# A hybrid decoder step on one core: eight 32-bit products of a weight piece ahead of its sixteen 16-bit products

## The chip, the cores and the metric

The kernel runs on one core of a Trainium2 chip. The metric is the device time of one execution in microseconds (us); the time of a kernel is the median of its runs.

## The reference, cut to what matters

One inference step of a two-layer decoder trunk for 320 tokens: a prompt of 256 and eight samples of 8. The first layer mixes tokens with a state-space model, the second with sparse attention; both have a gated feed-forward part with a short convolution. All arithmetic is float32. The dense products, which the change is about, are these:

```python
out = g * jax.nn.sigmoid(g @ w_glu + b_glu)        # 1024 x 1024
kv = (h @ w_kv)                                    # 1024 x 1536
proj = h @ w_qg                                    # 1024 x 1024, and the gates
o.reshape(bsz, nq, N_HEADS * HEAD_DIM) @ w_o       # 1024 x 1024
up = h @ w_up                                      # 1024 x 5632, in each layer
out = (jax.nn.silu(g) * a) @ w_down                # 2816 x 1024, in each layer
```

## The kernel before

Activations lie with features on the 128 partitions and the 320 tokens along the free axis. A dense matrix is cut into weight tiles of 128 x 128. One column of tiles (8 deep for a contraction of 1024, 22 deep for the down projection of 2816) gives 128 output features and is summed in one PSUM bank.

To keep float32 accuracy, each tile takes three products of 128 x 128 weights by 128 x 320 activations, all summed into the same bank:

- the weights rounded to a short 32-bit form (`wr`) by the rounded activations (line 493),
- what the rounding of the weights left (`lo`, 16 bits) by the upper halves of the rounded activations (line 494),
- the upper halves of the weights, read out of the ring in place (`ring_hi`), by what the rounding of the activations left (line 497).

Weights come from HBM in chunks of up to 2 MB into a ring of three slots (`chunk`, line 393); the SyncE queue loads chunk n when the last column that used chunk n - 3 is done. A chunk is worked up in pieces of eight tiles (`piece_list`, line 370; the last piece of a 22-tile column has six). ScalarE writes the rounded weights of a piece into one of three buffers and posts `hi_ready` (`high_parts`, line 984); VectorE then subtracts them from the weights to make `lo` and posts `lo_ready` (`low_parts`, line 1493). TensorE posts `lo_used` with the line 494 product of a piece's last tile, and ScalarE and VectorE wait for that before they write the same buffer again, three pieces later. Both engines do this in between the work that takes results out of PSUM, the convolution and the gating, in an order written out by hand.

TensorE's order is written out by hand too. `dense` (line 529) runs glu, kv, q and o (columns of 8) and down (columns of 22); `ffn` (line 573) runs up and calls `dense` for down. In columns of 8 the first three columns of a stage (and of each up) are interleaved, since the activations come one by one; all others go tile by tile. The first down column waits for each activation tile. Every tile is one call of `product` (line 483): it waits for `lo_ready` at a piece's first tile and issues the three products. In all there are 1344 tiles: glu, q and o 64 each, kv 96, up 352 twice, down 176 twice.

Of the kernel before, what the change touches and what calls it, by code (L numbers as in the profile page):

```python
# [16 lines left out]
P = 128  # L17
D, SEQ, DB, DS, PAST, PAGE = 1024, 256, 8, 8, 1024, 128
NH, KVH, GQA, HD = 16, 4, 4, 64
T = SEQ + DB * DS  # L20
NB = 1 + DB
KT = D // P
# [12 lines left out]
SPLIT, PIECE = 3, 8  # L35
SKEW = 2
RING = 3
# [14 lines left out]
def build_step(nc, dram):  # L52
# [8 lines left out]
    with ctx:  # L61
        sems = {}

        def S(name):
            if name not in sems:
                sems[name] = ctx.enter_context(nc.semaphore(name))
            return sems[name]
# [26 lines left out]
        def parts(v, v_low, n):  # L94


            return v.rearrange("p (k t) -> p k t", k=n), halves(v, n), low(v_low, n)
# [3 lines left out]
        ring_hi = ring.rearrange("p s n -> p (s n)").bitcast(BF16).rearrange("p (s n e) -> p s n e", s=RING, e=2)[:, :, :, 1]  # L101

        wr = rounded[:, AR + N_H:].rearrange("p (s n) -> p s n", s=SPLIT)
        lo_sb = sb("lo", SPLIT * PIECE * P // 2)[:, :]
        lo = lo_sb.bitcast(BF16).rearrange("p (s n) -> p s n", s=SPLIT)
# [22 lines left out]
        PS = ctx.enter_context(nc.psum_tensor("PS", [P, 8, 512], F32))  # L128
# [94 lines left out]
        hb = parts(hr, carve(KT * T // 2), KT)  # L223
# [59 lines left out]
        for u in range(units):  # L283
            n = 2 if u in (5, 9, 13) else 1
# [85 lines left out]
        pieces, piece_list = {}, []  # L370
# [109 lines left out]

        @block.tensor
        def _(pe):
            def product(out, name, tile, src, k, start, stop):


                n, first = place[name], tile - tile % PIECE
                p = pieces[name, first]
                if tile == first:
                    pe.wait_ge(S("lo_ready"), p + 1)
                at = P * (tile - first)  # L490
                xr, xh, xl = src
                w = ring_hi[:, n % RING, P * tile:P * tile + P]
                pe.matmul(out, wr[:, p % SPLIT, at:at + P], xr[:, k, :], start=start, stop=False)  # L493
                mm = pe.matmul(out, lo[:, p % SPLIT, at:at + P], xh[:, k, :], start=False, stop=False)  # L494
                if tile - first == piece_list[p][2] - 1:
                    mm.then_inc(S("lo_used"), 1)
                return pe.matmul(out, w, xl[:, k, :], start=False, stop=stop)  # L497

            def modulation(j):

# [28 lines left out]
            def dense(tag, chunks, kt, src, per, banks, ev, ready, norm=None, beside=None, ahead_of_sum=None):  # L529


                m = 0
                if kt == KT:
                    for step in range(KT + 2 * SKEW):
                        for i in range(3):
                            k = step - SKEW * i
                            if not 0 <= k < KT:
                                continue
                            if i == 0:
                                pe.wait_ge(S(ready[0]), ready[1] + k + 1)  # L540
                            mm = product(PS[:, banks[i], 0:T], chunks[0], KT * i + k, src, k, k == 0, k == KT - 1)
                            if k == KT - 1:
                                mm.then_inc(S(f"{tag}_mm"), 1)
                    for i in range(2):
                        if beside is not None:
                            beside(i)
                for name in chunks:
                    for i in range(per):
                        if kt == KT and m < 3:
                            m += 1  # L550
                            continue
                        if m >= len(banks):
                            pe.wait_ge(S(ev), m - len(banks) + 1)
                        for k in range(kt):
                            if m == 0:
                                pe.wait_ge(S(ready[0]), ready[1] + k + 1)
                            mm = product(PS[:, banks[m % len(banks)], 0:T], name, kt * i + k, src, k, k == 0, k == kt - 1)
                        mm.then_inc(S(f"{tag}_mm"), 1)
                        if beside is not None and m >= 1:
                            beside(m - 1)  # L560
                        m += 1
                if ahead_of_sum is not None:
                    modulation(ahead_of_sum)
                if norm is not None:
                    pe.wait_ge(S("sq_added"), (KT - 2) * nth_dense[norm])
                    pe.matmul(PS[:, 7, 0:T], C["ones"], h[:, 0, :], start=True, stop=False)
                    pe.wait_ge(S("sq"), KT * nth_norm[norm])
                    pe.matmul(PS[:, 7, 0:T], C["ones"], h[:, KT - 1, :], start=False, stop=True).then_inc(S("sum"), 1)

            def split_of(r):  # L570
                return "h_lo", KT * (nth_split[r] - 1)

            def ffn(l):
                ready = split_of((2, 7)[l])
                for step in range(KT + 2 * SKEW):
                    for i in range(3):
                        k = step - SKEW * i
                        if not 0 <= k < KT:
                            continue
                        if i == 0:  # L580
                            pe.wait_ge(S(ready[0]), ready[1] + k + 1)
                        mm = product(PS[:, i, 0:T], f"up{l}_0", KT * i + k, hb, k, k == 0, k == KT - 1)
                        if i == 1 and k == KT - 1:
                            mm.then_inc(S(f"up{l}_mm"), 1)
                for j in range(1, FT):
                    if j >= 3:
                        pe.wait_ge(S(f"up_ev{l}"), 2 * (j - 2))
                    if l == 0 and j == 2:
                        pe.wait_ge(S("mod_wide"), 7)
                    for a in range(1 if j == 1 else 0, 2):  # L590
                        for k in range(KT):
                            mm = product(PS[:, 2 * (j % 3) + a, 0:T], f"up{l}_{j // 2}", 16 * (j % 2) + KT * a + k, hb, k, k == 0, k == KT - 1)
                    mm.then_inc(S(f"up{l}_mm"), 1)
                dense(f"down{l}", [f"down{l}_{j}" for j in range(8)], FT, U, 1, down_banks, f"down{l}_ev", (f"u_lo{l}", 0), norm=(3, 8)[l])

# [7 lines left out]
            for q in range(16):  # L603
                e, f = q // 8, q % 8
                mm = pe.transpose(PS[:, q // 4, P * (q % 4):P * (q % 4) + P],
                                  BX[:, e, 4 * f:4 * f + 4, :].rearrange("p s c -> p (s c)"), ident)
# [93 lines left out]


            dense("glu", ["glu0", "glu1"], KT, gb, 4, (0, 1, 2, 3), "glu_ev", ("g_lo", 0), norm=1, ahead_of_sum=25)
            modulation(26)
            sums(2)
            modulation(27)
            ffn(0)


# [13 lines left out]
            for e in range(2):  # L722

                for hd in range(KVH):
                    for par in range(2):
                        hp = hd % 2
                        mm = pe.matmul(PS[64 * par:64 * par + 64, e, P * hd:P * hd + P], ident[:, 64 * hp:64 * hp + 64],
                                       KV[:, 2 * e + hd // 2, par:SEQ:2], start=True, stop=True)
                mm.then_inc(S("pair_mm"), 1)
            for e in range(2):  # L730
                pe.wait_ge(S("pair_ev"), e + 1)
                for l in range(16):
                    mm = pe.matmul(PS[:, 2 + e, 0:KVH * NCP], pw[:, e, l, :], XP[:, KVH * e:KVH * e + KVH, l:l + 8 * (NCP - 1) + 1:8],
                                   start=(l == 0), stop=(l == 15))
# [3 lines left out]
            for hp in range(2):  # L738
                mm = pe.matmul(PS[64 * hp:64 * hp + 64, 6, 0:2 * NCP], w2[:, 0, :], hp_[:, 0, hp:4:2, :], start=True, stop=True)
            mm.then_inc(S("pkc_mm"), 1)  # L740
            for hd in range(KVH):
                mm = pe.matmul(PS[0:NCP, 7, HD * hd:HD * hd + HD], hp_[:, 1, hd, :], w2[:, 1, :], start=True, stop=True)
# [4 lines left out]
            for n in range(2):  # L747
                for sl in range(2):
                    for hh in range(2):
                        at = 256 * sl + P * hh  # L750
                        mm = pe.transpose(PS[:, n, at:at + P], KV[:, (6, 10)[sl] + hh, P * n:P * n + P], ident)
                mm.then_inc(S("vt_mm"), 1)
            for sl in range(2):
                for hh in range(2):
                    mm = pe.matmul(PS[64 * sl:64 * sl + 64, 2, P * hh:P * hh + P], KV[:, (6, 10)[sl] + hh, SEQ:T], ident,
                                   start=True, stop=True)
# [6 lines left out]
            for k in range(KT):  # L763
                mm = pe.matmul(PS[0:3 * NH, 7, 0:DB * DS], wg[:, k, :], wk[:, k, SEQ:T], start=(k == 0), stop=(k == KT - 1))
            mm.then_inc(S("gate_mm"), 1)
            for qt in range(2):
                at = 64 + 3 * NH * qt
                for k in range(KT):
                    mm = pe.matmul(PS[:, 7, at:at + 3 * NH], wk[:, k, P * qt:P * qt + P], wg[:, k, :], start=(k == 0), stop=(k == KT - 1))
# [9 lines left out]
            for br in range(3):  # L779
                mm = pe.matmul(PS[:, 6, 64 * br:64 * br + 64], C["gate_spread"][0:3 * NH, P * br:P * br + P], gf[0:3 * NH, :],  # L780
                               start=True, stop=True)
# [1355 lines left out]
```

## Time and profile before

| | us |
|---|---|
| median of 3 runs | 1187.11 |
| lowest and highest run | 1184.83, 1187.62 |
| span of the profiled execution | 1183.7 |
| TensorE busy with matmuls | 1073.0 |
| VectorE busy | 813.5 |
| ScalarE busy | 559.0 |

The span runs from the first to the last instruction of one profiled execution; that execution's total is not recorded, and the median stands 3.4 us above the span. Busy times are unions: overlapping matmuls count once. A weight load and a matmul are two instructions, on two rows of the trace (PEld and PE), and a matmul's record overlaps the next one's.

In order of time the execution is: tables, the state-space mixer and the modulation (to 287 us), glu (to 322), up and down of the first layer (345 to 580), kv (600 to 646), q (667 to 699), attention (to 877), o (882 to 913), up and down of the second layer (934 to 1170).

### The profile page before, as it was taken

Reading aid. Unit: us, or ns where it says so; the run is one execution under the profiler, and the core shown is the slowest. Engines: PE = TensorE matmul, PEld = TensorE weight load, DVE = VectorE, ACT = ScalarE, POOL = GpSimd, SP = SyncE. Lnnn points to the kernel's source line nnn. Section 1 sums busy time; section 2 is a strip of 40 time slices with the busy share of each in tenths; the row PEclk is TensorE's granted clock in tenths of the full one; section 3 lists DMA queues with packets and bytes.
Section 4 is the critical chain, followed back from the end, with each engine's and each line's share of the span. In section 5 each row is a group of like instructions: output and inputs, shape, how many; then the busy total and the mean of one; then the engine's idle time right before and its main releaser. Section 6 shows DMA issues by size and latency. Waiting matters only on the chain.

```text
span 1183.7 us, 19329 instructions
## 1 busy us (share of the span) xinstructions
PE 1073.0 (91%) x6916; PEld 707.1 (60%) x6916; DVE 813.5 (69%) x1310; ACT 559.0 (47%) x1145; POOL 246.9 (21%) x392
## 2 busy tenths in 40 slices
PE   4789999998979999999879997889989699999995
PEld 1456566664636666666546864546666466666663
DVE  6897886988578777744573568864554687777434
ACT  3222112122657666654452426854446476666542
POOL 3275554550001121100010122014400021111000
PEclk9699989999989999999889997989989799999998
DMA  8866868877733343334602530037883033343331
GB/s 356 319 214 212 311 230 300 300 262 287 280 126 143 143 143 143 104 142 154 232 24 100 206 102 18 2 89 248 272 300 105 38 142 143 143 149 119 143 139 45
DMA packets 52530, 205.03 MB, mean 173 GB/s; under 512 B 7250, under 2 KB 36050, under 8 KB 41810
## 3 DMA queue, kind: packets, MB, share of 16 engines
q1 hardware_dynamic: 49362, 195.40, 45.6%
q0 software_dynamic: 3072, 8.39, 2.3%
q8 instruction: 55, 0.90, 0.3%
q14 instruction: 41, 0.34, 0.1%
HBM read 199.39 MB, written 4.38 MB: 172 GB/s over the span
## 4 chain that ended last, share of the span: by engine, by line
PE 74%; DVE 14%; ACT 4%; DMA 3%; issue 2%; SPq 2%; DVEq 0%; ACTq 0%
PE PS L494 17%; PE PS L493 16%; PE PS L497 14%; PE PS L654 8%; DVE space L1456 5%; PE PS L510 3%; PE PS L892 3%; DVE wk_sb L1456 3%; PE PS L683 2%; PE PS L521 2%; DVE rinv L1460 1%; PE PS L845 1%; PE PS L636 1%; PE PS L859 1%; PE PS L809 1%
## 5 line engine op out<-in xcount | busy, mean ns | idle before, releaser
L493 PE MATMUL PS<-space_rounded 128*128 128x320 f32 x1344 | 567.0, 422 | 27.6 <-DVE space L1456 20.8
L494 PE MATMUL PS<-space_rounded,lo 128*128 128x320 bf16 x1344 | 428.1, 319 | 0.0
L497 PE MATMUL PS<-space,ring 128*128 128x320 bf16 x1344 | 402.9, 300 | 0.0
L1456 DVE TENSOR_TENSOR lo<-ring,space_rounded 128x1024 bf16<-128x1024 f32 (+1 forms) x172 | 205.8, 1200 | 216.8 <-ACT space_rounded L994 215.1
L493 PEld LDWEIGHTS PS<-space_rounded 128*128 128x128 f32 x1344 | 255.6, 190 | 95.7 <-DVE space L1456 26.3
L994 ACT ACTIVATE space_rounded<-ring 128x1024 fp32r<-128x1024 f32 (+1 forms) x172 | 176.6, 1032 | 225.8 <-PE PS L494 221.7
L494 PEld LDWEIGHTS PS<-space_rounded,lo 128*128 128x128 bf16 x1344 | 129.9, 97 | 126.1 <-issue 4.1
L497 PEld LDWEIGHTS PS<-space,ring 128*128 128x128 bf16 x1344 | 135.6, 101 | 0.0
L654 PE MATMUL PS<-space 128*128 128x256 f32 x512 | 114.9, 383 | 0.0
L654 PEld LDWEIGHTS PS<-space 128*128 128x128 f32 x512 | 96.1, 190 | 27.9 <-issue 15.5
L1559 DVE SCALAR_TENSOR_TENSOR space<-space,vec_sb 128x336 f32<-128x336 f32 x176 | 91.7, 566 | 1.9 <-ACT space L1036 0.6
L1384 POOL COPY conv_rows<-space 128x4 f32<-128x4 f32 x44 | 30.1, 685 | 277.0 <-ACT space L1028 277.0
L510 PE MATMUL PS<-ring,silc 128*32 128x512 f32 x416 | 61.2, 682 | 13.4 <-DMA ring<-w_mod 9.8
L1456 DVE TENSOR_TENSOR space<-space 128x256 f32<-128x256 f32 (+6 forms) x196 | 64.7, 349 | 11.8 <-ACT space L1064 6.1
L1036 ACT ACTIVATE space<-space,vec_sb 128x336 f32<-128x336 f32 x88 | 54.0, 661 | 1.5
L1314 POOL DMA_DIRECT2D ring<-pool_k x32 | 23.0, 720 | 147.1 <-issue 147.1
L1234 ACT ACTIVATE space<-PS 128x512 f32<-128x512 f32 (+1 forms) x56 | 31.5, 589 | 39.6 <-PE PS L845 19.9
L521 PE MATMUL PS<-space,consts_sb 128*128 128x320 f32 x64 | 27.0, 595 | 24.7 <-ACT space L941 24.7
L1746 DVE TENSOR_TENSOR_SCAN space<-space 128x1280 f32<-128x1280 f32 x16 | 48.8, 3048 | 0.6
L892 PE MATMUL PS<-ring,space 128*128 128x256 f32 x192 | 46.1, 383 | 2.5 <-ACT space L1234 1.4
L1456 DVE TENSOR_TENSOR space<-PS,consts_sb 128x8 f32<-128x8 f32 (+5 forms) x69 | 27.1, 408 | 28.0 <-PE PS L716 18.0
L1357 POOL TENSOR_TENSOR space<-space 128x512 f32<-128x512 f32 x32 | 33.8, 1055 | 35.9 <-DVE space L1456 20.0
(225 smaller groups left out, 1366.4 us busy)
## 6 DMA issues: line engine op xcount, KB each, us to landing
ring<-w_mod SPq DMA_DIRECT2D x22, 2048.0 KB, 8.6
ring<-w_up SPq DMA_DIRECT2D x22, 2048.0 KB, 8.1
ring<-w_down SPq DMA_DIRECT2D x16, 1408.0 KB, 6.1
space<-pool_cmp SPq DMA_DIRECT2D x128, 128.0 KB, 2.9
ring<-w_mod_kv SPq DMA_DIRECT2D x4, 2048.0 KB, 10.4
ring<-w_kv SPq DMA_DIRECT2D x3, 2048.0 KB, 8.4
ring<-w_glu SPq DMA_DIRECT2D x2, 2048.0 KB, 7.9
space<-w_mod SPq DMA_DIRECT2D x2, 2048.0 KB, 16.8
```

The costliest lines, as they stand in the source:

```text
L493: pe.matmul(out, wr[:, p % SPLIT, at:at + P], xr[:, k, :], start=start, stop=False)
L494: mm = pe.matmul(out, lo[:, p % SPLIT, at:at + P], xh[:, k, :], start=False, stop=False)
L497: return pe.matmul(out, w, xl[:, k, :], start=False, stop=stop)
L510: mm = pe.matmul(PS[32 * g:32 * g + 32, 5, :], silc[:, 2 * (j % 4) + k, :], w[:, k, g, :], start=(j % 4 == 0 and k == 0), stop=(j % 4 == 3 ...
L521: mm = pe.matmul(PS[:, 7, 0:T], C["ones"], h[:, k, :], start=(k == 0), stop=(k == KT - 1))
L654: mm = pe.matmul(PS[:, 6, at:at + 256], w1[:, l, :], pages_of[:, :, l % 8, :], start=(l % 8 == 0), stop=(l % 8 == 7))
L892: mm = pe.matmul(PS[:, 7, 0:256], ops[c][0], ops[c][1], start=(c == 0), stop=(c == len(ops) - 1))
L994: act.activation(wr[:, p % SPLIT, 0:P * tiles], ring[:, n % RING, c:c + P * tiles], ACT.Copy).then_inc(S("hi_ready"), 1)
L1036: act.activation(CV[:, s, a, :], e[:, a, 0:CW], ACT.Identity, bias=conv_b[:, l, m:m + 1], scale=conv_w[:, l, m, 0:1]).then_inc(S(f"conv0_{ ...
L1456: return dve.tensor_tensor(out, a, b, op)
L1559: post(dve.scalar_tensor_tensor(out=CV[:, s, a, :], in0=XE[:, s, a, k:k + CW], scalar=conv_w[:, l, m, k:k + 1], in1=CV[:, s, a, :], op0=AL ...
L1746: post(dve.tensor_tensor_scan(zf, decay, zf, 0.0, ALU.mult, ALU.add), "scanned")
```

## The change

`product` is split into `high_product` (the 32-bit product, which waits for `hi_ready` at a piece's first tile) and `low_products` (the two 16-bit ones, which wait for `lo_ready`). A new helper, `column`, goes through a column piece by piece: the 32-bit products of all tiles of the piece, then the pairs of 16-bit products. All columns use it but the first three of each stage of 8-tile columns and the first of each down, which still go through `product`. What is summed into a bank is the same, in another order. Nothing changes on the other engines.

```diff
-            def product(out, name, tile, src, k, start, stop):
+            def high_product(out, name, tile, src, k, start):
+                p = pieces[name, tile - tile % PIECE]
+                if tile % PIECE == 0:
+                    pe.wait_ge(S("hi_ready"), p + 1)
+                at = P * (tile % PIECE)
+                pe.matmul(out, wr[:, p % SPLIT, at:at + P], src[0][:, k, :], start=start, stop=False)
+
+            def low_products(out, name, tile, src, k, stop):
                 n, first = place[name], tile - tile % PIECE
                 p = pieces[name, first]
                 if tile == first:
                     pe.wait_ge(S("lo_ready"), p + 1)
                 at = P * (tile - first)
-                xr, xh, xl = src
-                w = ring_hi[:, n % RING, P * tile:P * tile + P]
-                pe.matmul(out, wr[:, p % SPLIT, at:at + P], xr[:, k, :], start=start, stop=False)
-                mm = pe.matmul(out, lo[:, p % SPLIT, at:at + P], xh[:, k, :], start=False, stop=False)
+                mm = pe.matmul(out, lo[:, p % SPLIT, at:at + P], src[1][:, k, :], start=False, stop=False)
                 if tile - first == piece_list[p][2] - 1:
                     mm.then_inc(S("lo_used"), 1)
-                return pe.matmul(out, w, xl[:, k, :], start=False, stop=stop)
+                return pe.matmul(out, ring_hi[:, n % RING, P * tile:P * tile + P], src[2][:, k, :], start=False, stop=stop)
+
+            def product(out, name, tile, src, k, start, stop):
+                high_product(out, name, tile, src, k, start)
+                return low_products(out, name, tile, src, k, stop)
+
+            def column(out, name, tile, src, kt):
+                for first in range(0, kt, PIECE):
+                    ks = range(first, min(first + PIECE, kt))
+                    for k in ks:
+                        high_product(out, name, tile + k, src, k, k == 0)
+                    for k in ks:
+                        mm = low_products(out, name, tile + k, src, k, k == kt - 1)
+                return mm
@@ dense
-                        for k in range(kt):
-                            if m == 0:
+                        out = PS[:, banks[m % len(banks)], 0:T]
+                        if m == 0:
+                            for k in range(kt):
                                 pe.wait_ge(S(ready[0]), ready[1] + k + 1)
-                            mm = product(PS[:, banks[m % len(banks)], 0:T], name, kt * i + k, src, k, k == 0, k == kt - 1)
+                                mm = product(out, name, kt * i + k, src, k, k == 0, k == kt - 1)
+                        else:
+                            mm = column(out, name, kt * i, src, kt)
@@ ffn
-                        for k in range(KT):
-                            mm = product(PS[:, 2 * (j % 3) + a, 0:T], f"up{l}_{j // 2}", 16 * (j % 2) + KT * a + k, hb, k, k == 0, k == KT - 1)
+                        mm = column(PS[:, 2 * (j % 3) + a, 0:T], f"up{l}_{j // 2}", 16 * (j % 2) + KT * a, hb, KT)
```

## Rows read from the trace of the kernel before

**Rows 1.** The page's part 1: busy us (share of the span) and instructions.

```profile
PE 1073.0 (91%) x6916; PEld 707.1 (60%) x6916; DVE 813.5 (69%) x1310; ACT 559.0 (47%) x1145; POOL 246.9 (21%) x392
```

**Rows 2.** Windows view: stretch, its length, each engine's busy time, clock, DMA share, GB/s.

```profile
core 0: us, PE busy (x) PEld busy (x) DVE busy (x) ACT busy (x) POOL busy (x), PEclk, DMA share, GB/s
350.00:500.00 150.00, 150.00 (x1025) 103.24 (x1023) 115.49 (x191) 98.91 (x169) 28.07 (x63) 1.00 0.37 132
512.00:577.00 65.00, 64.92 (x442) 44.68 (x442) 25.73 (x27) 28.29 (x41) 0.00 (x0) 1.00 0.52 187
942.00:1092.00 150.00, 150.00 (x1025) 103.18 (x1025) 115.28 (x186) 98.92 (x168) 27.67 (x63) 1.00 0.37 132
```

**Rows 3.** Groups by line, 350 to 500 us: busy, mean ns | idle before, releaser.

```profile
L493 PE MATMUL PS<-space_rounded 128*128 128x320 f32 x342 | 142.6, 417 | 0.0
...
L1456 DVE TENSOR_TENSOR lo<-ring,space_rounded 128x1024 bf16<-128x1024 f32 x42 | 51.5, 1225 | 32.8 <-ACT space_rounded L994 32.2
L994 ACT ACTIVATE space_rounded<-ring 128x1024 fp32r<-128x1024 f32 x43 | 45.2, 1050 | 49.8 <-PE PS L494 49.8
```

**Rows 4.** Chain of waits in the up stage: start us, us, what.

```profile
397.55 0.15 PE PS L493
397.69 0.16 PE PS L494
397.85 0.14 PE PS L497
```

**Rows 5.** Timeline of the matmuls in the up stage: start us, us, instruction.

```profile
400.36 0.42 PE L493 MATMUL PS<-space_rounded 128*128 128x320 f32 x1
400.62 0.32 PE L494 MATMUL PS<-space_rounded,lo 128*128 128x320 bf16 x1
400.77 0.30 PE L497 MATMUL PS<-space,ring 128*128 128x320 bf16 x1
400.80 0.42 PE L493 MATMUL PS<-space_rounded 128*128 128x320 f32 x1
```

**Rows 6.** A stretch of glu at half clock: chain of waits, then the windows view.

```profile
295.14 0.27 PE PS L493
295.41 0.29 PE PS L494
295.70 0.27 PE PS L497
...
294.20:297.20 3.00, 3.00 (x12) 1.78 (x13) 2.83 (x8) 0.00 (x0) 0.00 (x0) 0.50 0.99 422
```

**Rows 7.** Timeline of the weight loads beside rows 5.

```profile
400.33 0.19 PEld L493 LDWEIGHTS PS<-space_rounded 128*128 128x128 f32 x1
400.61 0.10 PEld L494 LDWEIGHTS PS<-space_rounded,lo 128*128 128x128 bf16 x1
400.63 0.10 PEld L497 LDWEIGHTS PS<-space,ring 128*128 128x128 bf16 x1
```

**Rows 8.** Timeline of 32-bit weight loads around 655 us (products of 60 columns).

```profile
654.88 0.64 PEld L733 LDWEIGHTS PS<-space,ring 128*128 128x128 f32 x5
```

**Rows 9.** Timeline around a rotation product in q: matmuls, then a weight load.

```profile
686.38 0.70 PE L716 MATMUL PS<-wk_sb,consts_sb 128*128 128x320 f32 x2
686.67 0.55 PE L493 MATMUL PS<-space_rounded 128*128 128x320 f32 x1
...
686.65 0.19 PEld L493 LDWEIGHTS PS<-space_rounded 128*128 128x128 f32 x1
```

**Rows 10.** Chain of waits at the end of glu.

```profile
308.52 9.76 DMA ring<-w_up
...
320.58 1.05 ACT space_rounded L994
```

**Rows 11.** The wait instructions of line 489: count, ns min/median/max.

```profile
L489 PEldq EVENT_SEMAPHORE  x79: 51/51/51, 286.9 to 1157.4; - x79
```

**Rows 12.** TensorE's waits: for whom, us in total, times, longest.

```profile
PE PS L493 <- DVE space L1456: 20.8, 4, 7.1
...
PE PS L493 <- DVE lo L1456: 6.6, 4, 4.1
```

## The prediction

> **What bounds the kernel now.** I read the page's busy shares first: TensorE is busy 91% of the span [rows 1]. That is a mean over unlike stages, so the stretches that the change touches are read one by one in the windows view. At the full clock (1.00, 2.4 GHz), in the up stage of a feed-forward layer (350 to 500 us) TensorE is busy 150.00 of 150.00 us, VectorE 115.49, ScalarE 98.91, the DMA engines 0.37; in the down stage (512 to 577 us) TensorE 64.92 of 65, ScalarE 28.29, VectorE 25.73, DMA 0.52 [rows 2]. The second layer's up window reads the same within 0.3 us. So there the products themselves set the time, and only what one product costs counts. The groups of the up window add that L493 had no idle time ahead of it, while the two engines that make the weight pieces spend their waits on TensorE (ScalarE) and on ScalarE (VectorE) [rows 3].
>
> Next, what does one product cost? I call the rounded 32-bit product of L493 r, and the 16-bit ones of L494 and L497 h and l. 1025 products in 150 us are 146.3 ns each, 439 ns a tile of three [rows 2]. The chain of waits, which goes from end to end, splits it: r 0.15, h 0.16, l 0.14 us [rows 4]. Start plus duration in the timeline gives the ends 400.78 (r), 400.94 (h), 401.07 (l), 401.22 (r): steps of 0.16, 0.13 and 0.15 [rows 5]. Within that rounding I take r after l 146, h after r 158, l after h 136 ns, 440 in all. At half clock an l takes 0.27 us [rows 6], so 0.135 is what 320 columns cost at the full clock when nothing is in the way; r at half clock takes 0.27 too, so r streams as fast as l, but h still takes 0.02 more (0.29). A tile therefore holds 440 - 3 x 136 = 32 ns that belong to no stream: 22 ahead of h and 10 ahead of r.
>
> The weight loads show where these come from. The load of h begins at 400.61, and h ends at 400.94, 330 ns later; the r in front ended at 400.78, and as a record runs on some 0.16 us past its columns (l: 0.30 - 0.136), r's columns ended at about 400.62, where that load begins. The load of r begins at 400.33, as the l in front starts (400.33 by its period of 0.44), and r ends 450 ns later [rows 5, 7]. So a load of h waits for the r in front, and a load of r, which is recorded at 0.19 us against 0.10 for the 16-bit ones, is just too long for one product of 136.
>
> **The change part by part.** It reorders TensorE's instructions alone: no product, load, DMA or instruction of another engine is added or taken away. In columns that go through the new helper, eight r (six in the last piece of a 22-tile column) come first, then the h and l pairs. The first three columns of each 8-tile stage and of each up stage (24 tiles, six times) and the first column of each down stage (22 tiles, twice) keep the order r, h, l. What is reordered: glu 5 columns of 8, kv 9, q 5, o 5, up 41 twice, so 106; and 14 down columns of 22 (pieces of 8, 8 and 6): 848 + 308 = 1156 of the 1344 tiles.
>
> Per piece of eight the transitions become l-r once, r-r seven times, r-h once, h-l eight times and l-h seven times. Three are in the trace: 146, 158 and 136. Two are not.
>
> l-h: both loads are the 0.10 us kind, and the load of l begins 20 ns after that of h, well before h's columns [rows 7]. That is the nearest row: 136. From above it is 158, if h's 22 ns belong to h whatever stands in front. Under 136 it cannot be, since the columns take that long.
>
> r-r: no two r stand together in the trace. From below 136, the columns again. The two nearest rows are loads of the same size and recorded length. In L733 such loads follow each other at (0.64 - 0.19) / 4 = 112 ns [rows 8], less than 136, so they would hide. In L716 a load of r begins at 686.65 inside a 32-bit product that ends at 687.08, and that r ends at 687.22, 0.14 us after it, with no extra [rows 9]: a load of r can run beside a 32-bit stream. If it begins only when the columns in front begin, as behind l, it shows 10 ns: 146. I take 140, between 136 and 146. The far bound is that the load of r waits for the r in front as h's load does: h's load began 170 ns before r's end (400.61 against 400.78), and a load of r needs 450 ns to its product's end, so r-r would be 450 - 170 = 280 ns [rows 5, 7]. That is the second rival.
>
> The sum for a piece of eight: 146 + 7 x 140 + 158 + 15 x 136 = 3324 against 8 x 440 = 3520: 196 ns less (224 with 136, 154 with 146). For a column of 22: 3 x 146 + 19 x 140 + 3 x 158 + 41 x 136 = 9148 against 9680: 532 less (608, 418).
>
> Which of this is on the path? Up and down run end to end on TensorE [rows 2]; in kv, q and o the chain of waits is the same r, h, l. Not glu: behind its fourth column the chain leaves TensorE for the load of w_up, 9.76 us, and a ScalarE piece made from it at 320.58 [rows 10]. The ring slot of that load is freed by that fourth column, so it starts one column's gain earlier, 0.2 us, and the other four columns' gain is lost. So 101 x 0.196 + 0.2 + 14 x 0.532 = 19.8 + 0.2 + 7.4 = 27.4 us (31.3 with 136; 21.6 with 146).
>
> The waits. Each piece now has two: hi_ready ahead of the first r, lo_ready ahead of the first h, eight r later. Behind the hi_ready wait stand the piece's r; ScalarE posts it before VectorE can make lo at all, so it is never later than the wait it replaces. Behind the lo_ready wait stand the h and l, which got about 1.1 us more room. A semaphore instruction takes 51 ns of the sequencer [rows 11]; TensorE shows no idle time at the 42 pieces of the up window [rows 3], so it is hidden by products already issued. Uncovered, 172 more would cost 172 x 0.051 = 8.8 us. L493's waits for lo, 6.6 us in four, and for activations, 20.8 in four, lie at stage starts [rows 12], which keep their order: I take nothing for them. lo_used is still posted by the h of the last tile, one product from the end of the piece, so ScalarE's and VectorE's buffers come free as before; ring slots come free with the last l.
>
> What is next in line? A pair of up columns goes from 7.04 to about 6.65 us; VectorE's share of it is 115.49 / 150 x 7.04 = 5.4 us, ScalarE's 4.6 [rows 2]. Both fit. The DMA share rises from 0.37 to 0.39, in the down stage from 0.52 to 0.55.
>
> The profiled span is 1183.7 us; its own execution's total is not given, and the median of the runs, 1187.1, lies 3.4 above. The 27.4 us lie inside the span, so I take them off the median: 1159.7.
>
> **The rivals.** *Loads hide: 1155.8 to 1165.5.* The forecast. For it: the L733 and L716 rows. Against: r-r itself is not shown.
>
> *Each r waits for the r in front: about 1300.* With 280 for r-r a piece of eight costs 4304, 784 more, and a column of 22 11808, 2128 more: 106 x 0.784 + 14 x 2.128 = 83.1 + 29.8 = 113 us slower. It decides from r-r over 168 ns, where the seven steps eat up what the piece saves. For it: h's load does wait for r's stream, at both clocks (0.16 and 0.29 us). Against: L716's row, where it is a load of r that runs beside a 32-bit product. The Trainium skill, "TensorE: Matmul & The Clock Gate", Part 3, The mechanism, has a rule that gives this result: a weight load overlaps a running matmul only when the two use different row groups, and here all use all 128 rows. By that rule the kernel would be near 1300; the trace already speaks against it as it stands, since the load of r runs inside l (400.33) and inside L716's product.
>
> *The price belongs to h, not to the change of kind: 1177 to 1187.* With l-h at 158 a piece saves only 7 x (146 - 136) = 70 ns at best, a long column 190: 101 x 0.070 + 14 x 0.190 = 9.7 us, and nothing with r-r at 146. Against: 22 ns stay 20 at half clock, and h's load is the only one that begins that late.
>
> *A wait takes the place: about 1176.* If the chain of a weight piece (ScalarE 1.05, VectorE 1.23 us, each in order behind the conv work) no longer keeps up, the 82 up columns keep their pace: 27.4 - 82 x 0.196 = 11.3 us saved. Against: no TensorE idle time today and 1.2 us of VectorE free in each pair.
>
> **How the numbers follow.** Loads hide 0.74, r waits for r 0.14, h's own price 0.07, a wait 0.05. About 0.3% (3.6 us) can be told from no change. Range: the forecast's 1155.8 to 1165.5, widened by the runs' spread of 3 us at the low end and up to the wait's case and the edge of h's own price at the high one: 1153 to 1178; left out are the slow rival and most of h's. Faster 0.82 (forecast, the wait, part of h's own price), same 0.04, slower 0.14.
>
> **What would show it.** In the chain of waits of the up stage: runs of eight L493 at 0.14 us, then one L494 at 0.16 and fifteen 16-bit products at 0.14, about 1083 products in 150 us. Loads of r on the weight-load engine some 0.14 us apart. L493 at 0.28 would make the second rival right; L494 still at 0.16 behind L497 the third; idle time ahead of L494 put down to lo the fourth. A dip of the granted clock inside the up stage would spoil the sum.

## The result and the profile after

The changed kernel takes 1168.34 us (median of 4 runs, 1167.88 to 1170.07) against 1187.36 before (4 runs): a ratio of 0.984, 95% interval 0.982 to 0.986. That is 19.0 us less. The forecast was 27.4 us less, so the time lies 8.6 us above the forecast of 1159.7. It lies inside the range of 1153 to 1178, but 2.8 us above the upper end of the forecast's own case, 1155.8 to 1165.5. The profiled spans are 1166.9 and 1183.7 us.

First the busy shares of the page and, from the windows view, stretches of up, down and the second up, as in [rows 1, 2]:

```profile
PE 1057.0 (91%) x6916; PEld 744.4 (64%) x6916; DVE 813.4 (70%) x1310; ACT 559.8 (48%) x1145; POOL 243.7 (21%) x392
...
350.00:485.00 135.00, 135.00 (x953) 105.27 (x950) 106.05 (x174) 90.97 (x155) 25.58 (x57) 1.00 0.38 136
512.00:560.00 48.00, 48.00 (x341) 37.50 (x339) 19.72 (x20) 21.38 (x30) 0.00 (x0) 1.00 0.45 157
930.00:1080.00 150.00, 150.00 (x1058) 116.59 (x1058) 117.10 (x190) 100.97 (x173) 28.23 (x65) 1.00 0.38 134
```

In these stretches TensorE is still the bound, all of the time and at the full clock, and does 1058 products in 150 us instead of 1025; 1083 were forecast. In the changed kernel r is line 489, h line 498 and l line 501. The groups of 350 to 485 us, beside [rows 3], show no idle time ahead of h, the product that now carries the wait for `lo`:

```profile
L498 PE MATMUL PS<-space_rounded,lo 128*128 128x320 bf16 x315 | 89.3, 305 | 0.0
...
L1016 ACT ACTIVATE space_rounded<-ring 128x1024 fp32r<-128x1024 f32 x40 | 42.2, 1054 | 43.4 <-PE PS L498 43.4
```

Where the time went is in the chain of waits of the up stage (start us, us, what), which answers to [rows 4]:

```profile
398.99 1.17 PE PS L489 x8
400.16 0.16 PE PS L498
400.32 0.14 PE PS L501
400.45 0.14 PE PS L498
400.60 0.14 PE PS L501
```

and in the timeline of the weight loads beside it, which answers to [rows 7]:

```profile
398.70 1.20 PEld L489 LDWEIGHTS PS<-space_rounded 128*128 128x128 f32 x8
400.00 0.10 PEld L498 LDWEIGHTS PS<-space_rounded,lo 128*128 128x128 bf16 x1
400.01 0.10 PEld L501 LDWEIGHTS PS<-space,ring 128*128 128x128 bf16 x1
```

Eight r take 1.17 us, 146 ns each: what an r cost before. The first h behind them takes 0.16, as every h did before, and all later products 0.14. Eight loads of r follow each other at (1.20 - 0.19) / 7 = 144 ns beside the running r, while the load of h still begins when the last r's columns end. A step is the time from the end of one product to the end of the next. The medians of the steps over the up stage tell the two 0.14 apart: r behind l 146, r behind r 146, h behind r 156 to 158, l behind h 136, h behind l 141 ns. The profile models the ends of matmuls, so a single step rests on that model; the pace of the stage does not, and it agrees: 24 products at 135 us / 953 take 3.40 us, and these steps add up to 3401 ns with h behind r at 158.

So most of the gain has one source. Of the 158 ns of an h, 17 go when the product in front is an l. 1156 tiles pass through the helper, in 106 + 14 x 3 = 148 pieces, and the first h of a piece still pays: (1156 - 148) x 17 ns = 17.1 us. Measured from the first to the last dense product of each stage in the timeline, the six dense stages are 20.0 us shorter together (614.0 to 594.0). TensorE's waits for `lo` inside these stages fell too, from 6.6 to 3.9 us, which makes 2.7 us more. The rest of the execution, which the change does not touch, was 3.2 us longer in this one profiled execution (569.7 to 572.9); over the profiled executions of this study it lay between 569.4 and 577.2.

### The profile page after: what moved, and what is told of

The parts are those of the page before. It is cut to its first block, busy times and chain, and to the rows that moved or that the text cites. A ratio compares the mean times of both kernels' runs of the same rounds, so it can differ in the third digit from the quotient of the medians.

```text
span 1166.9 us, 19329 instructions
## 1 busy us (share of the span) xinstructions
PE 1057.0 (91%) x6916; PEld 744.4 (64%) x6916; DVE 813.4 (70%) x1310; ACT 559.8 (48%) x1145; POOL 243.7 (21%) x392
## 4 chain that ended last, share of the span: by engine, by line
PE 78%; DVE 13%; ACT 3%; SPq 2%; DMA 2%; issue 2%; DVEq 0%; ACTq 0%
PE PS L489 17%; PE PS L498 17%; PE PS L501 16%; PE PS L676 8%; DVE space L1478 4%; PE PS L530 3%; PE PS L914 3%; DVE wk_sb L1478 3%; PE PS L705 2%; PE PS L541 2%; DVE rinv L1482 1%; PE PS L831 1%; PE PS L658 1%; PE PS L867 1%; PE PS L881 1%
## 5 line engine op out<-in xcount | busy, mean ns | idle before, releaser
L498 PE MATMUL PS<-space_rounded,lo 128*128 128x320 bf16 x1344 | 389.4, 309 | 3.9 <-DVE lo L1478 3.9
L501 PE MATMUL PS<-space,ring 128*128 128x320 bf16 x1344 | 383.1, 300 | 0.0
L489 PE MATMUL PS<-space_rounded 128*128 128x320 f32 x1344 | 294.3, 341 | 21.1 <-DVE space L1478 20.8
L489 PEld LDWEIGHTS PS<-space_rounded 128*128 128x128 f32 x1344 | 212.8, 190 | 43.0 <-DVE space L1478 26.7
L501 PEld LDWEIGHTS PS<-space,ring 128*128 128x128 bf16 x1344 | 132.8, 99 | 39.5
L530 PE MATMUL PS<-ring,silc 128*32 128x512 f32 x416 | 59.9, 668 | 14.2 <-DMA ring<-w_mod 10.5
L1478 DVE TENSOR_TENSOR space<-PS,consts_sb 128x8 f32<-128x8 f32 (+5 forms) x69 | 27.1, 408 | 29.6 <-PE PS L738 17.1
L530 PEld LDWEIGHTS PS<-ring,silc 128*32 128x32 f32 x416 | 13.9, 116 | 44.6 <-issue 33.0
```

Of the source, the lines that this page charges most:

```text
L489: pe.matmul(out, wr[:, p % SPLIT, at:at + P], src[0][:, k, :], start=start, stop=False)
L498: mm = pe.matmul(out, lo[:, p % SPLIT, at:at + P], src[1][:, k, :], start=False, stop=False)
L501: return pe.matmul(out, ring_hi[:, n % RING, P * tile:P * tile + P], src[2][:, k, :], start=False, stop=stop)
L530: mm = pe.matmul(PS[32 * g:32 * g + 32, 5, :], silc[:, 2 * (j % 4) + k, :], w[:, k, g, :], start=(j % 4 == 0 and k == 0), stop=(j % 4 == 3 ...
L1478: return dve.tensor_tensor(out, a, b, op)
```

## The experiments

Each is the changed kernel with the edit shown. Ratios are against the kernel before on the same chip.

### The two waits alone

```diff
             def column(out, name, tile, src, kt):
-                for first in range(0, kt, PIECE):
-                    ks = range(first, min(first + PIECE, kt))
-                    for k in ks:
-                        high_product(out, name, tile + k, src, k, k == 0)
-                    for k in ks:
-                        mm = low_products(out, name, tile + k, src, k, k == kt - 1)
+                for k in range(kt):
+                    mm = product(out, name, tile + k, src, k, k == 0, k == kt - 1)
                 return mm
```

> The old order r, h, l in every column, but with both waits of the change: hi_ready ahead of the first r of a piece, lo_ready ahead of its first h. First theory (the gain lies in the h products that no longer stand behind an r, 158 against 141 ns; the waits are hidden and bring nothing): the time of before, within 0.3%, steps r 146, h 158, l 136 ns, 440 ns a tile. Rival (the split wait lets r start early and brings the gain): near the changed kernel, about 1.5% faster than before.

Measured: 1187.32 us (10 runs) against 1186.84 (13), ratio 1.001 (0.999 to 1.003). The chain of waits of its up stage is that of before:

```profile
421.85 0.15 PE PS L489
422.00 0.16 PE PS L498
422.16 0.14 PE PS L501
```

No gain or loss of the waits can be told from these runs, whose interval goes from 0.1% faster to 0.3% slower: the gain comes with the order. TensorE's waits for `lo` are 5.7 us in this run's profile, where they were 6.6 in four before [rows 12]; the rest of their fall to 3.9 in the changed kernel comes with the order too.

```profile
PE PS L498 <- DVE lo L1474: 5.7, 4, 3.9
```

### Groups of two tiles

```diff
-                for first in range(0, kt, PIECE):
-                    ks = range(first, min(first + PIECE, kt))
+                for first in range(0, kt, 2):
+                    ks = range(first, min(first + 2, kt))
```

> The change with groups of two tiles instead of eight: r r h l h l. First theory (17 ns for each h that does not stand behind an r, nothing from r behind r): half of the 1156 tiles gain, 578 x 17 = 9.8 us less than before, ratio about 0.992; steps r 146, h behind r 158, h behind l 141, l 136. Rival (long runs of r are what brings the gain, or pieces of r that start ahead of lo): a small part of it, under 5 us.

Measured: 1177.83 us, ratio 0.992 (0.990 to 0.995), 9.0 us less than before. The chain of waits shows one h in two at the old price:

```profile
420.95 0.29 PE PS L489 x2
421.24 0.16 PE PS L498
421.40 0.14 PE PS L501
421.54 0.14 PE PS L498
421.68 0.14 PE PS L501
```

Half of the h relieved, about half of the gain. Runs of r are worth nothing in themselves: two of them take 0.29 us.

### First all h of a piece, then all l

```diff
                     for k in ks:
-                        mm = low_products(out, name, tile + k, src, k, k == kt - 1)
+                        middle_product(out, name, tile + k, src, k)
+                    for k in ks:
+                        mm = last_product(out, name, tile + k, src, k, k == kt - 1)
```

`middle_product` and `last_product` are the two halves of `low_products`.

> In each piece eight r, then eight h, then eight l. In the changed kernel an h behind an l takes 141 ns and an l behind an h 136. If the 5 ns are the price of h's own operands, h behind h takes 141 too, the piece costs what it costs in the changed kernel (about 3400 ns) and the time is that of the changed kernel within 0.3%. If they are the price of the alternation, h behind h and l behind l take 136: 7 x 5 = 35 ns less a piece of eight, 19 x 5 = 95 ns less a column of 22, 101 x 0.035 + 14 x 0.095 = 4.9 us faster than the changed kernel (ratio to before about 0.980 instead of 0.984).

Measured: 1167.62 us, ratio 0.984 (0.982 to 0.986), the changed kernel's. Three rows of the chain of waits hold the prices (h, l, and the r of the next piece):

```profile
420.61 1.15 PE PS L503 x8
421.76 1.09 PE PS L510 x8
422.84 1.17 PE PS L489 x8
```

Eight l are 136 ns each. Eight h are 1.15 us: one at 156 and seven at 142. So the 5 ns go with h, whatever stands in front of it.

### r behind r: load, columns or a fixed price?

Two runs change the columns that r streams:

```diff
-                pe.matmul(out, wr[:, p % SPLIT, at:at + P], src[0][:, k, :], start=start, stop=False)
+                cols = T if start else 256
+                pe.matmul(out[:, 0:cols], wr[:, p % SPLIT, at:at + P], src[0][:, k, 0:cols], start=start, stop=False)
```

> The changed kernel, but each r except the first of a column streams 256 columns instead of 320 (the 64 sample tokens get no 32-bit product there). First theory (r behind r is set by the weight load, which begins with the columns in front and takes about 144 ns): r behind r stays at 146 ns. Rival (r streams at 146 ns per 320 columns): 117 ns. Should the load run ahead of the columns in front, as the 112 ns between loads in L733 allow: 112 ns. h behind r: its load begins when r's columns end, so it stays at about 158 less 27 for the shorter r, some 131 ns.

and, in the columns of the helper,

```diff
...
+                j = min(k, src[0].shape[1] - 2)
+                pe.matmul(whole[:, 0:400], wr[:, p % SPLIT, at:at + P], src[0][:, j:j + 2, 0:200], start=start, stop=False)
```

> The changed kernel, but in the columns that go through the helper r streams 400 columns (200 of a tile of activations and 200 of the next one) instead of 320, so what is summed is not the dense product. With 256 columns r behind r took 118.6 ns, with 320 146. If 10 ns are fixed and the rest goes with the columns at 0.425 ns each: 146 + 80 x 0.425 = 180. If the whole 146 go with the columns: 182.5. If it is the load that shows at 320 columns and is hidden at 400: 170. h behind r stays at 158 in all of them.

The chain of waits, of the run with 256 columns (where the first r of a column keeps 320) and then of the run with 400:

```profile
420.77 0.98 PE PS L490 x8
421.75 0.16 PE PS L499
```

```profile
421.67 1.45 PE PS L498 x8
423.12 0.16 PE PS L507
```

Median steps of r behind r: 119 ns at 256 columns, 146 at 320, 181 at 400. The load is not what shows, since at 256 columns the step falls to 119 and the loads follow. My theory that the 10 ns were the end of a load that is too long fell here. The means are 118.6, 146.1 and 180.2: 27.5 ns for 64 columns and 34.1 for 80 are 0.43 ns a column both times, which leaves some 9 ns that do not go with the columns at this clock. The fixed price (119 at 256 columns, 180 at 400) is nearer than the pure rate (117 and 182.5) at both ends, at 400 by the mean alone.

One number of the expectation was wrong by its own theory: I wrote 131 for h behind the shorter r. The chain counts from the end of the r in front, and h's load begins when that r's columns end, so the step stays at 158, as measured. The timeline of that run shows the load move with the columns: matmuls first, then the load.

```profile
401.26 1.25 PE L490 MATMUL PS<-space_rounded 128*128 128x320 f32 x8
402.35 0.32 PE L499 MATMUL PS<-space_rounded,lo 128*128 128x320 bf16 x1
...
402.35 0.10 PEld L499 LDWEIGHTS PS<-space_rounded,lo 128*128 128x128 bf16 x1
```

The last r ends at 402.51; its columns end some 0.16 us earlier, and at 402.35 the load of h begins. The times (1138.56 and 1207.23 us, one run each) are those of fewer and more columns.

### l behind r instead of h

In `low_products`, with the column body of the first experiment:

```diff
-                mm = pe.matmul(out, lo[:, p % SPLIT, at:at + P], src[1][:, k, :], start=False, stop=False)
-                if tile - first == piece_list[p][2] - 1:
+                last = tile - first == piece_list[p][2] - 1
+                if not last:
+                    pe.matmul(out, ring_hi[:, n % RING, P * tile:P * tile + P], src[2][:, k, :], start=False, stop=False)
+                mm = pe.matmul(out, lo[:, p % SPLIT, at:at + P], src[1][:, k, :], start=False, stop=False if last else stop)
+                if last:
                     mm.then_inc(S("lo_used"), 1)
-                return pe.matmul(out, ring_hi[:, n % RING, P * tile:P * tile + P], src[2][:, k, :], start=False, stop=stop)
+                    mm = pe.matmul(out, ring_hi[:, n % RING, P * tile:P * tile + P], src[2][:, k, :], start=False, stop=stop)
+                return mm
```

> The order r, l, h for all tiles of a piece but its last, in every column, with the waits of the change. First theory (whatever 16-bit product stands behind an r pays 17 ns, because its weight load begins only when r's columns end; h has 5 ns of its own wherever it stands): l behind r 153, h behind l 141, r behind h 146 ns: 440 a tile, the time of before within 0.3%. Rival (the whole 22 ns belong to the pair r-h): l behind r 136, h behind l 141, r behind h 146: 423 a tile, some 15 us less than before.

Measured in one run: 1189.42 us beside 1186.74 of before, also one run. The chain of waits: r, then l, then h.

```profile
422.26 0.15 PE PS L489
422.41 0.15 PE PS L500
422.56 0.14 PE PS L501
```

Median steps 146, 153 and 141. The price of 17 ns moved from h to l. It belongs to the place behind an r, not to h, and this order saves nothing: a tile stays at 440, and the six dense stages at 613.8 us against 614.0 before.

The start of glu runs at half clock, and this run shows there what the full clock cannot. First the windows view of 295 to 298 us, then its chain of waits, h, r, l, h:

```profile
295.00:298.00 3.00, 3.00 (x13) 1.85 (x12) 2.83 (x8) 0.00 (x0) 0.00 (x0) 0.50 0.95 403
...
295.10 0.27 PE PS L501
295.36 0.27 PE PS L489
295.63 0.29 PE PS L500
295.92 0.27 PE PS L501
```

At half clock r and h take 267 ns, as an l behind an h does, and the l behind an r 293. So the price behind an r is 26 ns there, while the 10 ns of r and the 5 ns of h show at the full clock alone.

### A 16-bit product in r's place

```diff
-                pe.matmul(out, wr[:, p % SPLIT, at:at + P], src[0][:, k, :], start=start, stop=False)
+                w16 = wr[:, p % SPLIT, at:at + P].bitcast(BF16).rearrange("p (n e) -> p n e", e=2)[:, :, 1]
+                pe.matmul(out, w16, src[1][:, k, :], start=start, stop=False)
```

> The changed kernel, but the first product of a tile takes the upper 16 bits of the rounded weights and of the rounded activations, with a 16-bit load, instead of the rounded 32-bit operands (a coarser product). First theory (10 ns belong to a 32-bit product, 17 to the 16-bit product behind it, 5 to a product that reads its activations at every second 16-bit place, as h does): this product behind itself 141, h behind it 141 or 142, nothing at 158; a tile near 418, and the 144 plus 44 tiles that keep the old order gain 22 ns each too, so about 1344 x 5 + 336 x 17 = 12 us less than the changed kernel. Rival (the 10 and 17 ns belong to the place in the order, not to the 32-bit kind): 146 and 158 as in the changed kernel, and its time.

Measured in one run: 1157.95 us. The six dense stages take 583.5 us, 10.5 less than in the changed kernel (594.0), where 12 were expected. The chain of waits:

```profile
420.83 1.13 PE PS L490 x8
421.96 0.14 PE PS L499
422.10 0.14 PE PS L502
```

141 ns each, and the h behind them at 142: with r's 32-bit operands both its own extra and the 17 ns behind it are gone. The 5 ns that stay fit activations read at every second place, as in h, which the next run tests.

### h with contiguous activations

```diff
-                mm = pe.matmul(out, lo[:, p % SPLIT, at:at + P], src[1][:, k, :], start=False, stop=False)
+                mm = pe.matmul(out, lo[:, p % SPLIT, at:at + P], src[2][:, k, :], start=False, stop=False)
```

> The changed kernel, but h reads what the rounding of the activations left, which lies contiguous in 16 bits, instead of the upper halves of the rounded activations, which lie at every second 16-bit place (so the product of what the rounding of the weights left is not the right one). If h's 5 ns are the price of its spread activations: h behind l 136, h behind r 153; 1344 x 5 = 6.7 us less than the changed kernel. If they are the price of the change from l to h or of its weights: 141 and 158, the time of the changed kernel.

Measured in one run: 1158.06 us. The chain of waits gives eight r, then h, l, h:

```profile
420.08 1.17 PE PS L489 x8
421.25 0.15 PE PS L498
421.40 0.14 PE PS L501
421.54 0.14 PE PS L498
```

Median steps: h behind l 136, h behind r 152. The 5 ns are the price of the spread activations. The six dense stages are 7.1 us shorter than in the changed kernel (586.9 against 594.0), near the 6.7 expected; the 10 us between this single run and the changed kernel's median have the rest in stretches that the edit does not touch.

### A version faster than both

The two edits that follow from this: GpSimd copies the upper halves of the activations to a contiguous place in the up stages, and the interleaved starts issue the r of a step together.

```diff
+        xh_c = wk[:, 4:8, :].rearrange("p k t -> p (k t)").bitcast(BF16).rearrange("p (k t) -> p k t", t=T)
@@ GpSimd, ffn
+                for k in range(KT):
+                    if k == 0:
+                        pool.wait_ge(S("h_lo"), KT * nth_split[(2, 7)[l]])
+                    pool.tensor_copy(xh_c[:, k, :], hb[1][:, k, :]).then_inc(S("xh_c"), 1)
@@ TensorE, ffn
+                hc = (hb[0], xh_c, hb[2])
...
+                    if j == 2:
+                        pe.wait_ge(S("xh_c"), KT * (l + 1))
...
-                        mm = column(PS[:, 2 * (j % 3) + a, 0:T], f"up{l}_{j // 2}", 16 * (j % 2) + KT * a, hb, KT)
+                        mm = column(PS[:, 2 * (j % 3) + a, 0:T], f"up{l}_{j // 2}", 16 * (j % 2) + KT * a, hc if j >= 2 else hb, KT)
@@ TensorE, the interleaved start of up (that of dense likewise)
-                        mm = product(PS[:, i, 0:T], f"up{l}_0", KT * i + k, hb, k, k == 0, k == KT - 1)
+                        high_product(PS[:, i, 0:T], f"up{l}_0", KT * i + k, hb, k, k == 0)
+                    for i in range(3):
+                        k = step - SKEW * i
+                        if not 0 <= k < KT:
+                            continue
+                        mm = low_products(PS[:, i, 0:T], f"up{l}_0", KT * i + k, hb, k, k == KT - 1)
```

> The changed kernel with two more edits that the runs so far point to. In both up stages GpSimd copies the upper halves of the rounded activations into a contiguous place that is free then (half of wk), and the up columns from the third pair on read h's activations there; and in the interleaved starts of the 8-tile stages the r of a step stand ahead of its h and l. If the 5 ns are the price of h's spread activations, h behind l takes 136 in the up stage and 640 tiles gain 5 ns: 3.2 us; the starts lose 12 h behind r in each of six stages, 72 x 17 = 1.2 us where TensorE sets the pace. Together 3 to 4.4 us less than the changed kernel: ratio to before about 0.981 where the changed kernel stands at 0.984. Rival (GpSimd's copies slow VectorE down, or TensorE waits for them): the time of the changed kernel or above, with idle time ahead of the second pair of up.

> The changed kernel itself once more, beside the run above on the same chip: ratio to before 0.984 within its interval.

Measured: 1164.18 us (5 runs), ratio 0.980 (0.978 to 0.983), beside 1168.62 and 0.985 (0.983 to 0.987) for the changed kernel run beside it: 4.4 us less, and the two intervals do not overlap. The six dense stages take 590.1 us against 594.0. In the up columns that read the copy h behind l takes 136 ns. The windows view of its up stage has 966 products in 135 us, where the changed kernel had 953, and VectorE at 107.37 us, so GpSimd's copies do not hold it up:

```profile
350.00:485.00 135.00, 135.00 (x966) 107.61 (x964) 107.37 (x176) 92.53 (x158) 30.64 (x69) 1.00 0.39 141
```

## Why the prediction was right, and where its size was off

**What bounds the kernel** was right: TensorE in the dense stages, at the full clock in the stretches shown, nothing waiting behind the new order there. The wait case (0.05) did not come: idle time ahead of h is 0.0 in the up stage. The only wait for `lo` left, 3.9 us at the start of glu, answers to the longest of [rows 12], 4.1:

```profile
PE PS L498 <- DVE lo L1478: 3.9, 1, 3.9
```

**The known steps** were right: r behind l 146, h behind r 158, l behind h 136, all unchanged.

**r behind r** was taken as 140 between 136 and 146 and is 146, the upper end. The step that failed here is the reading of [rows 9]: I put the end of the r behind L716 0.14 us behind that product, "with no extra". The rows are rounded to 10 ns; the five such places of the trace give 142 to 146 ns. That row held the answer: the load of that r is recorded to 686.84, 0.24 us before L716's product ends, and the r still took 10 ns more than an l. So the 10 ns are not the end of a load, as I read them, but belong to r at the full clock, and no order can save them: behind r, h, l and L716 it takes the same. This costs 7 x 6 = 42 ns of the 196 a piece.

**h behind l** was taken as 136, the lower end, and is 141. The 22 ns of h were put down to the wait for r alone; 5 of them are its spread activations. The third rival had the mechanism with the wrong share: 5 of 22 belong to h, 17 to the place. The argument against it, that "22 ns stay 20 at half clock", took two unlike prices for one: at half clock the whole 26 ns (293 against 267) belong to the place and none to h. This costs 7 x 5 = 35 ns a piece.

With both, a piece of eight is 146 + 7 x 146 + 158 + 8 x 136 + 7 x 141 = 3401, which saves 119 instead of 196, and a column of 22 saves 323 instead of 532: 101 x 0.119 + 0.2 + 14 x 0.323 = 16.7 us. The two runs of up and down shrank by 7.4 and 8.0 us where these steps give 41 x 0.119 + 7 x 0.323 = 7.1 each; kv, o, glu and q shrank by 2.1, 1.3, 0.7 and 0.6.

**The waits for `lo`** were put at nothing, since they "lie at stage starts [rows 12], which keep their order". One of the four does not: it is the wait of 1.3 us at 614.40, inside kv, at its fourth column, which goes through the helper.

```profile
PE PS L493 <- DVE lo L1456: 1.3, 1, 1.3
```

That wait is gone in the changed kernel, and so are the two of 0.6 at the start of down; glu's went from 4.1 to 3.9. This is 2.7 us. With 16.7 for the steps and 0.4 for the rest of glu's gain it makes 19.8 of the 20.0 us by which the dense stages are shorter. How the sum falls on the single stages fits less well: o has some 0.7 us that neither term gives, and with the waits alone it was already 0.8 shorter. So two terms of the sum were too large by 10.7 us together, and the waits and glu too small by 3.1. That the miss came to 8.6 us and not to over 10 is luck, and the time lies inside the range only because that was widened for the wait's case and the edge of h's own price, of which neither came as it was priced.

**glu** was a small miss. The chain no longer leaves TensorE for the w_up load of [rows 10]; it stays with the products to the last one at 322.80 and the ScalarE step behind it, so glu's gain came through whole, some 0.6 us instead of 0.2.

**The slow rival** (each r waits for the r in front, 280 ns) is refuted by the loads of r that follow each other at 144 ns beside running r's. The rule of the Trainium skill, "TensorE: Matmul & The Clock Gate", Part 3, The mechanism, that a weight load overlaps a running matmul only in different row groups, does not hold for r behind r here: all use all rows, and eight of them took 1.17 us where 280 each behind the first would have been 2.1. For the 16-bit load behind an r it describes what is seen, a load that begins at 400.00, when the columns of the last r end, but the same load behind an l is not held up: h behind l takes 136 ns when its activations are contiguous.

## What to carry to other kernels

Where products of two kinds alternate, price each step by what stands in front of it, and try an order that makes the dear change of kind rare; here the price sat on the first 16-bit product behind a 32-bit one, and grouping by two had already won half of it. Before an extra few ns are put down to a load or a wait, look for a place in the trace where that cause is absent and see whether they are still there, and read it finer than the rounding of the rows. An operand read with gaps can cost time on every product, and then a contiguous copy on an idle engine pays.

## What the runs showed of the hardware

- A 16-bit product behind a rounded 32-bit one costs 16 to 17 ns more than behind a 16-bit one, whichever of the two it is (l 153 against 136, h 158 against 141), at the full clock; at half clock 26 ns (293 against 267). Its weight load begins only when the columns in front have ended, also with 256 columns (402.35), and that load comes earlier behind a 16-bit product; that the late load is the whole of the price fits every run but was not tried apart from the change of kind itself. A 32-bit load is not held up so.
- At the full clock a rounded 32-bit product of 320 columns takes 146 ns whatever stands in front (r, h, l or the 32-bit product of L716), 10 more than a 16-bit one; with 256 and 400 columns 119 and 181. At half clock it takes 267 ns, as a 16-bit one does. What the part of some 9 ns is that does not go with the columns stays open.
- 320 activations read at every second 16-bit place cost 5 ns more than contiguous ones at the full clock (141 against 136) and nothing at half clock (267 both). Weights read so cost nothing: l's are, at 136.
- Why a 16-bit load waits for a 32-bit product's columns and a 32-bit load does not stays open.
